# Collecting the sparse rows and the last projection as one stage, the norm factor applied to the product

**Trace summary.** How to read it: one execution, slowest core, us unless ns; L and a number is a source line. 1 busy time by engine, 2 the same in 40 slices (tenths; PEclk the granted TensorE clock), 3 DMA queues, 4 the chain that set the end, 5 groups by cost and what they waited for, 6 DMA issues and landing times. The chain is left out here.

```text
span 2859.9 us, 51511 instructions
## 1 busy us (share of the span) xinstructions
PE 2543.3 (89%) x20574; PEld 2150.3 (75%) x20574; DVE 1439.2 (50%) x3162; ACT 1040.3 (36%) x1840; POOL 881.7 (31%) x782
## 2 busy tenths in 40 slices
PE   7986887997857988899999888799999999999969
PEld 6985874884437968899999878577777777777748
DVE  3356434316544233398999745344444444444443
ACT  2132111225522111244444466444445444544431
POOL 0000000000000000010111644677777777777710
PEclk9998997997967999899999999999999999999979
DMA  3200003313012111255555444999999999999932
GB/s 121 86 30 23 4 5 102 121 64 113 28 45 82 62 64 43 84 182 187 184 187 183 141 158 175 338 354 342 342 342 348 352 338 353 347 343 346 342 118 71
DMA packets 206887, 511.24 MB, mean 179 GB/s; under 512 B 31938, under 2 KB 99010, under 8 KB 205186
## 3 DMA queue, kind: packets, MB, share of 16 engines
q1 hardware_dynamic: 150338, 340.04, 35.0%
q0 software_dynamic: 56320, 167.98, 16.1%
HBM read 463.49 MB, written 48.56 MB: 179 GB/s over the span
## 5 line engine op out<-in xcount | busy, mean ns | idle before, releaser
L2368 POOL TENSOR_TENSOR wide<-wide,sif 128x2048 f32<-128x2048 f32 (+1 forms) x10 | 52.7, 5266 | 1544.6 <-DVE wide L2484 1544.6
L2618 POOL DMA_INDIRECT dots<-dots,place x320 | 366.8, 1146 | 125.7 <-issue 96.0
L2622 POOL DMA_INDIRECT v_row<-in_peer_v,expert x320 | 364.0, 1138 | 97.5 <-issue 97.5
L2753 DVE TENSOR_TENSOR v_lo<-v_raw,v_hi 128x1024 fp32r<-128x1024 f32 x128 | 157.0, 1227 | 370.2 <-ACT v_hi L2702 370.2
L2233 PE MATMUL ps<-h_hi,u_hi 128*128 128x320 f32 x1024 | 322.1, 315 | 11.1 <-DVE u_lo L2390 11.1
L2233 PE MATMUL ps<-h_lo,u_hi 128*128 128x320 f32 x1024 | 317.9, 310 | 0.0
L2233 PE MATMUL ps<-h_hi,u_lo 128*128 128x320 f32 x1024 | 317.4, 310 | 0.0
L2644 PE MATMUL ps<-h_hi,u_hi 128*128 128x256 f32 x1024 | 298.7, 292 | 11.4 <-DVE u_lo L2748 11.4
L2644 PE MATMUL ps<-h_lo,u_hi 128*128 128x256 f32 x1024 | 290.5, 284 | 0.0
L2644 PE MATMUL ps<-h_hi,u_lo 128*128 128x256 f32 x1024 | 290.2, 283 | 0.0
L2644 PEld LDWEIGHTS ps<-h_hi,u_hi 128*128 128x128 f32 x1024 | 196.0, 191 | 85.6 <-issue 68.9
(11 more groups left out here) (490 smaller groups left out, 5223.0 us busy)
## 6 DMA issues: line engine op xcount, KB each, us to landing
u_raw<-in_peer_u SPq DMA_DIRECT2D x256, 512.0 KB
v_raw<-in_peer_v SPq DMA_DIRECT2D x128, 512.0 KB
dots<-dots SPq DMA_DIRECT2D x128, 160.0 KB, 1.8
g<-gate_matrix SPq DMA_DIRECT2D x32, 512.0 KB, 7.9
wt<-in_w_in SPq DMA_DIRECT2D x24, 512.0 KB, 3.6
pages<-in_cmp_pages SPq DMA_DIRECT2D x64, 128.0 KB, 2.0
kv_pages<-in_sel_pages SPq DMA_DIRECT2D x64, 128.0 KB, 2.0
wt<-in_w_zg SPq DMA_DIRECT2D x16, 512.0 KB, 3.6
```

The source lines that it names most:

```text
L2368: nc.gpsimd.tensor_tensor(hot4, hot4, which, ALU.mult).then_inc(numbered, 1)
L2618: nc.gpsimd.indirect_dma_start(dots[:, s:s + 1], None, dots_flat, bass.IndirectOffsetOnAxis(f.place[:, s:s + 1], 0)).then_inc(d_got[s % SL ...
L2622: nc.gpsimd.indirect_dma_start(v_row(s), None, v_rows, bass.IndirectOffsetOnAxis(f.expert[:, s:s + 1], 0)).then_inc(v_got[s % SLOTS], 16)
L2753: nc.vector.tensor_tensor(v_lo[:, j % 2], v_raw[:, j % RV], v_hi[:, j % 2].bitcast(F32), ALU.subtract).then_inc(v_parted, 1)
```

**Starting point.**

| | before |
|---|---|
| time, median of 3 runs | 2877.39 us (2876.46 to 2884.38) |
| the profiled execution's span | 2859.9 us |
| last product of the expert stage begins | at 2742.17 us |
| TensorE busy over the span | 2543.3 us (89%) |
| 2680 to 2700 us, in the expert stage: TensorE busy, granted clock, DMA share | 20.00 of 20 us, 1.00, 0.98 |
| ScalarE, weight tile rounded (`w_hi`, L2912), mean | 1052 ns |
| VectorE, weight tile's rest (`w_lo`, L2934), mean | 1219 ns |
| VectorE, product with the value (L2954), mean | 752 ns |
| VectorE, sum into x (L2956), mean | 758 ns |
| VectorE, add of the transposed rows to x (L2842, L2843), mean | 691 and 214 ns |
| VectorE, reciprocal of the factor (L192) | 3752 ns |

**Task.**

```python
x = x + merged @ lp['w_out']
x = x + peer_ffn(rmsnorm(x, lp['ffn_norm']), lp)
x = x + jax.nn.sigmoid(rmsnorm(x, lp['ple_norm']) @ lp['ple_w_gate']) * (p_l @ lp['ple_w_in'])

def rmsnorm(x, g):
    y = xf * lax.rsqrt(jnp.mean(xf * xf, -1, keepdims=True) + RMS_EPS)
    return (y * g).astype(x.dtype)
```

**Patch.**

`collect_stage` and `embed_stage` are replaced by one `finish_stage`. The first two blocks of 128 sparse rows are loaded in the expert stage once their stores have landed, and the last 64 rows at its end. ScalarE copies two of the four dense results. The split operand of the projection is now x times the gain, without the norm factor; the product of each tile is multiplied by `rs` on VectorE before the sigmoid. Tile 0 is multiplied between the transposes. Four split weight tiles are held instead of two, the value weights are loaded in one piece, the value products use one pair of banks and are copied to SBUF, and the last tile is finished in two halves. Of the removed stages, shown above, only the headings are repeated in the diff.

```diff
--- before.py
+++ after.py
@@ -2527,7 +2527,7 @@
             ch.link(nc.vector.tensor_copy(f.place[:], place[:]))
-def experts_stage(k, h, f, us):
+def experts_stage(k, h, f, us, ys, ys_in):
@@ -2547,6 +2547,8 @@
     stored_at = {j + 3: bs for j, bs in fetched.items()}
     taking = {j + 1: bs for j, bs in mixing.items()}
     last_step = max(NT - 1, max(taking))
+    collected_at = {(n + 1) * P // BT + 4: n for n in range(TX // P)}
     v_rows = k.d["peer_v"].rearrange("a p n -> (a p) n")
     dots_flat = k.dots_dram.rearrange("e (t o) -> (e t) o", o=1)
     h_hi, h_lo = h
@@ -2605,12 +2607,19 @@
                     sp.wait_ge(laid, 2 * b + 2)
                     sp.dma_start(k.y_dram[b * BT:(b + 1) * BT, :], rows[0:P:32, b % 2, :]).then_inc(stored[b % 2], 16)
+                    if b in collected_at:
+                        n = collected_at[b]
+                        for e in range(2):
+                            sp.wait_ge(stored[e], 16 * ((n + 1) * P // BT) // 2)
+                        sp.dma_start(ys[:, n], k.y_dram[n * P:(n + 1) * P, :]).then_inc(ys_in, 16)
                 if j and j % EG == 0 and j // EG - 1 + RG < NT // EG:
                     sp.wait_ge(gated, j)
                     load_g(j // EG - 1 + RG)
             for n in range(2):
                 sp.wait_ge(stored[n], 16 * NB // 2)
+            sp.dma_start(ys[0:TX % P, TX // P], k.y_dram[TX // P * P:TX, :]).then_inc(ys_in, 16)
         @block.gpsimd
         def _(pool):
@@ -2740,6 +2749,9 @@
                     round_v(j + 1)
                 if 0 <= j + 1 < NT:
                     gelu(j + 1)
+            act.wait_ge(down, NT)
+            for n in range(2, 4):
+                nc.scalar.activation(yd[:, 1, (n % 2) * 512:(n % 2) * 512 + 512], k.bank(n), ACT.Copy)
         @block.vector
         def _(dve):
@@ -2784,176 +2796,230 @@
                     part_v(j + 1)
                 gate_rows(j)
             dve.wait_ge(down, NT)
-            for n in range(4):
-                last = nc.vector.tensor_copy(yd[:, n // 2, (n % 2) * 512:(n % 2) * 512 + 512], k.bank(n))
-def collect_stage(k, us):
+            for n in range(2):
+                last = nc.vector.tensor_copy(yd[:, 0, n * 512:n * 512 + 512], k.bank(n))
+def finish_stage(k, h, us, ys, ys_in):
     nc = k.nc
     full, rest = TX // P, TX % P
+    RW = 4
     yd = us.tiles[:, 0:TD // P].rearrange("p n c t -> p n (c t)")
+    gate_pair = lambda n: (4, 0, 2)[n % 3]
+    value_after = {0: 0, 1: 1, 2: 2, 3: 3, 4: 4, 5: 5, 6: 7}
+    h_hi, h_lo = h
     with ExitStack() as ctx:
...
+        wt = k.sb(ctx, "wt", [P, RW, KD, P])
+        w_hi = k.sb(ctx, "w_hi", [P, RW, KD, P], F32R)
+        w_lo = k.sb(ctx, "w_lo", [P, RW, KD, P], F32R)
+        wv = k.sb(ctx, "wv", [P, KD, 2, P])
+        p = k.sb(ctx, "p", [P, 2, T])
+        values = k.sb(ctx, "values", [P, KD, T])
+        sig = k.sb(ctx, "sig", [P, 2, T])
         sums = SquareSums(k, ctx, 6)
...
+        w_in = k.sems(ctx, *[f"w_in{e}" for e in range(RW)])
+        (p_in, wv_in, turned, added, h_rounded, h_lowered, w_rounded, w_parted, valued, kept, multiplied, scaled, gated,
+         made, stored, chain) = k.sems(ctx, "p_in", "wv_in", "turned", "added", "h_rounded", "h_lowered", "w_rounded",
+                                       "w_parted", "valued", "kept", "multiplied", "scaled", "gated", "made", "stored", "chain")
         block = ctx.enter_context(nc.Block())
         @block.sync
         def _(sp):
...
+            def load_w(n):
+                sp.dma_start(wt[:, n % RW].rearrange("p c n -> p (c n)"), k.d["w_ple"][n][:, 0:KD * P]).then_inc(
+                    w_in[n % RW], 16)
+            load_w(0)
+            load_w(1)
+            sp.dma_start(p.rearrange("p c t -> p (c t)"), k.d["p"]).then_inc(p_in, 16)
+            sp.dma_start(wv.rearrange("p n c m -> p n (c m)"),
+                         k.d["w_ple"].rearrange("n p c -> p n c")[:, :, KD * P:]).then_inc(wv_in, 16)
+            load_w(2)
+            load_w(3)
+            for n in range(RW, KD):
+                sp.wait_ge(w_parted, n - RW + 1)
+                load_w(n)
+            for n in range(KD - 1):
+                sp.wait_ge(made, n + 1)
+                sp.dma_start(k.d["out_y"][n], k.x[:, n, :]).then_inc(stored, 16)
+            for s in range(2):
+                part = slice(s * TH, (s + 1) * TH)
+                sp.wait_ge(made, KD + s)
+                sp.dma_start(k.d["out_y"][KD - 1][:, part], k.x[:, KD - 1, part]).then_inc(stored, 16)
+            sp.wait_ge(stored, 16 * (KD + 1))
         @block.tensor
         def _(pe):
...
+            def turn(c):
+                if c >= 2:
+                    pe.wait_ge(added, c - 1)
                 cols = slice(c * P, (c + 1) * P)
...
+                b = 2 * (c % 2)
                 for n in range(TD // P):
                     nc.tensor.transpose(k.ps[:, b, n * P:(n + 1) * P], yd[:, n, cols], k.ident[:])
                 for n in range(full):
                     nc.tensor.transpose(k.ps[:, b, TD + n * P:TD + (n + 1) * P], ys[:, n, cols], k.ident[:])
                 nc.tensor.transpose(k.ps[:, b + 1, 0:rest], ys[0:rest, full, cols], k.ident[0:rest, 0:rest]).then_inc(turned, 1)
...
-def embed_stage(k, h, weights):
...
+            def gate(n, c, s):
+                for m, (lhs, r) in enumerate(three_passes(w_hi[:, n % RW, c, :], w_lo[:, n % RW, c, :], h_hi, h_lo)):
+                    mm = nc.tensor.matmul(k.bank(gate_pair(n) + s, TH), lhs, r[:, c, s * TH:(s + 1) * TH],
+                                          start=c == 0 and m == 0, stop=c == KD - 1 and m == 2)
+                return mm
             def value(n):
+                if n == 0:
+                    pe.wait_ge(p_in, 16)
+                    pe.wait_ge(wv_in, 16)
+                    pe.wait_ge(sums.mean, 1)
+                else:
+                    pe.wait_ge(kept, n)
                 for c in range(2):
                     for s in range(2):
...
+                        mm = nc.tensor.matmul(k.bank(6 + s, TH), wv[:, n, c, :], p[:, c, s * TH:(s + 1) * TH], start=c == 0,
+                                              stop=c == 1)
+                mm.then_inc(valued, 1)
+            def sum_and_gate(c):
+                sums.sum(pe, c)
+                if c == 0:
+                    pe.wait_ge(w_parted, 1)
+                pe.wait_ge(h_lowered, c + 1)
+                gate(0, c, 0)
+                mm = gate(0, c, 1)
+                if c == KD - 1:
+                    mm.then_inc(multiplied, 1)
+            pe.wait_ge(ys_in, 16 * (full + 1))
             for c in range(KD):
...
+                turn(c)
+                if c >= 2:
+                    sum_and_gate(c - 2)
+            sum_and_gate(KD - 2)
+            sum_and_gate(KD - 1)
+            for n in range(1, KD):
+                pe.wait_ge(w_parted, n + 1)
+                if n < 3:
+                    pe.wait_ge(added, KD - 2 + n)
+                else:
+                    pe.wait_ge(scaled, n - 2)
+                if n < KD - 1:
+                    for c in range(KD):
+                        gate(n, c, 0)
+                        mm = gate(n, c, 1)
+                        if n == 1 and c == 3:
+                            value(0)
+                        if n == 6 and c == 3:
+                            value(6)
+                    mm.then_inc(multiplied, 1)
+                    value(n if n < 6 else 7)
+                else:
+                    for s in range(2):
+                        for c in range(KD):
+                            mm = gate(n, c, s)
+                        mm.then_inc(multiplied, 1)
         @block.scalar
         def _(act):
             def high(n):
...
+                act.wait_ge(w_in[n % RW], 16 * (n // RW + 1))
+                if n >= RW:
+                    act.wait_ge(multiplied, n - RW + 1)
+                nc.scalar.activation(w_hi[:, n % RW], wt[:, n % RW], ACT.Copy).then_inc(w_rounded, 1)
+            def keep(n):
+                act.wait_ge(valued, n + 1)
+                nc.scalar.activation(halves(values[:, n, :]), k.pair(6), ACT.Copy).then_inc(kept, 1)
+            high(0)
+            for c in range(KD):
+                act.wait_ge(added, c + 1)
+                nc.scalar.activation(h_hi[:, c, :], k.x[:, c, :], ACT.Copy, scale=k.par("ple_norm", c)).then_inc(h_rounded, 1)
+                sums.square(act, c)
+                if c in (2, 4, 6):
+                    high(c // 2)
+            sums.root(act)
+            keep(0)
+            for n in range(KD):
+                s = n - (KD - 1)
+                if n < KD - 1:
+                    act.wait_ge(scaled, n + 1)
+                    nc.scalar.activation(sig[:, n % 2, :], sig[:, n % 2, :], ACT.Sigmoid).then_inc(gated, 1)
+                if n + RW < KD:
+                    high(n + RW)
+                if n + 1 < KD:
+                    keep(n + 1)
+            for s in range(2):
+                part = sig[:, (KD - 1) % 2, s * TH:(s + 1) * TH]
```

(52 more changed lines are left out.)

**After the run.** Run time went down by 0.81%.

| | before | after |
|---|---|---|
| time, median of 5 runs | 2877.39 us (2867.8 to 2885.69) | 2851.86 us (2849.59 to 2855.41) |
| ratio of times | | 0.9919, 95% interval 0.9900 to 0.9938 |
| the profiled execution's span | 2859.9 us | 2849.0 us |
| first product of the expert stage | 1804.9 us | 1817.0 us |
| last product of the expert stage begins | 2742.2 us | 2754.9 us |

The kernel became 25.5 us faster by the medians. The two spans differ by 10.9 us only, since the profiled execution of the changed kernel came 12.1 us later to the expert stage, through code that the change does not touch. The expert stage lasted 937.3 us before and 937.9 us after. The comparison that counts is the last line: 23.6 us less from the last expert product to the end. All experiments are read in that measure, each from one profiled execution.

A forecast was written before the change was run, and what follows sets the result against it. The last stage was taken as bound by TensorE once started: 2752 plus 17.5 and 6.4 gives 2776, plus 60.3 gives 2836, plus a tail of about 4 gives 2840.5 against 2859.9 us. Predicted time 2858 us, range 2847 to 2868.

The forecast's parts named there:

- The hole goes: Between sums of squares and projection: TensorE's second idle stretch, about 2770 to 2782 us, is removed; products follow at full clock.
- Little gain at the start: Last stage's start: rows come some 5 us earlier, but splitting the first weights stalls the transposes until about 2752 us.
- The tail of the last tile: End of the last stage: halving the last tile cuts the tail from 4.8 us to about 4.
- The end: End of the profiled span: about 2840.5 us against 2859.9, 19 us less.
- The row loads hide in the expert stage: Expert stage: the two early row loads, 1 MB, should hide behind TensorE.
- The slower side: Merged phase, following tiles: clock stays 0.50, costing some 24 us; row loads delay experts 4 us; about 2886 us; slower 0.02.

**Why the prediction was right in the main and off at the start.**

The measured time is 2851.86 us. The main cause of the gain is that TensorE no longer stands still, and no longer slows down, between the sums of squares and the projection, because the norm factor is applied to the product. In the kernel before this hole was 12.3 us, and the first two tiles behind it took 16.9 us where they take 12.8 at the full clock (0.7 us of it a second wait for split weights). With everything of the change kept except the factor's place, TensorE waited 7.8 us, the clock fell to 0.50 once more, and the end came 9.7 us later. This is the largest single part of the 23.6 us, not the whole.

The 23.6 us from the last expert product to the end (117.7 to 94.1 us) divide by the runs as follows. The runs start from different kernels and each stage is read from one execution, so these are not exact shares.

| part | shown by | us |
|---|---|---|
| factor on the product | changed kernel with the factor put back on the operand | 9.7 |
| sparse rows early | changed kernel with the rows late: 6.1; kernel before with the rows early: 6.3 | 6.1 |
| first weights early | kernel before with the weights requested one stage earlier; the hole shrank by 2.6 us, and 0.7 us came from rows that happened to arrive sooner | 3.2 |
| four split tiles, three pairs of banks, last tile in halves | what is left over; not run alone | 4.6 |
| sum | | 23.6 |

For the remainder of 4.6 us the traces show three pieces, 4.1 us together: the wait of 1.5 us ahead of the third tile is gone, the tail fell from 4.8 to 4.1 us, and the hole that is left with the factor on the operand is 7.8 us with four split tiles ready, against 9.7 us where the weights were only requested early. That the buffers and banks cause them is argued from the order of the work, not shown by a run.

Point by point:

- The hole goes: right. It was forecast that tile 0 would run between the transposes and the next tiles at once behind it, at the full clock. The merged phase and the rest took 24.0 and 61.0 us, together 85.1 us against 84.2 forecast; 0.68 us of the difference is the wait ahead of the first sum.
- Little gain at the start: wrong, and the largest miss. The forecast took three transposes for blocked by the weights' split on VectorE, put the stage's effective start at 2752 us, and so gave the early rows next to nothing. The start is 2747.1 us on the same scale (2759.83 less the 12.7 us by which the profiled execution was late). The split holds up the second addition, but no transpose before the fourth needs it; the first three overlap the transfer, and TensorE lost only 0.68 us, ahead of the first sum of squares, which waited for ScalarE to round the weights first. With the rows requested late the end came 6.1 us later. The transfer and the transposes were added where they run side by side.
- The tail of the last tile: right, 4.1 us against about 4.
- The end: forecast 2840.5 us on the scale of the kernel before, measured 2836.3. It is the miss at the start, 4.9 us, less some 0.8 us by which the two phases were set too low.
- The row loads hide in the expert stage: in line with the traces, but not separated from variation. The expert stage took 937.3 us before, 937.9 us in the changed kernel with the loads, and 942.1 us with them taken out of it again.
- The slower side, TensorE kept at the lower clock through the merged phase: it did not happen. TensorE had almost no gaps there: in the chain of waits its work follows without a break from the first sum on. The granted clock was 0.50 from 2760 to 2765, 0.72 in the next 5 us, and 1.00 from 2770.
- The wait of 1.5 us ahead of the third tile was part of the time before but was not named in the forecast. It did not spoil the sum, because the time after was built up from the durations of what remained.

The forecast was 19 us less, the traces show 23.6, the medians 25.5, and the ratio of 0.9919 stands for 23.3. These differences are smaller than the interval, which reaches from 17.8 to 28.8 us (2877.39 us times 0.0062 and times 0.0100). The intervals are this wide because single runs of one kernel lie far apart, with the rows requested late from 2842.29 to 2868.75 us.

That idle time also costs clock is what the Trainium skill says, in "TensorE: Matmul & The Clock Gate", Part 1: "the default state is throttled, and activity releases the throttle." The traces agree: the granted clock was 0.50 after 12.3, 7.8 and 4.5 us of idleness, and with the factor put back on the operand about 3 us lost in the products that follow.

The 4.5 us that TensorE still waits for the rows begin with the last store, whose completion the following load awaits 1.85 us. The Trainium skill, "DMA: Bandwidth & Descriptors", Latency and other measured facts, speaks of a fixed cost of about 2 us for a DMA, most of it the receipt from memory. The trace agrees with the size; how the 1.85 us divide it does not show.

**What to carry to other kernels.**

When a normalisation stands ahead of a projection, multiply by the factor behind the product: a factor per token commutes with the sum over channels, and root, reciprocal, scaling and splitting then run beside the products. The price is one more VectorE product per tile, hidden here but for 0.5 us at the end of the last tile. Not tried here was to keep the factor on the operand and to fill the 7.8 us with value products, which do not need it (1.94 us a tile). A transfer that ends a hole in the chain of waits is not the hole's size; ask what would end it next (here the weights ended 12.3 us of idleness, and without their wait 9.7 us remained). When a new stage waits for two things, let the engine's own work run against the slower one before adding them up.

**What the runs showed of the hardware that was not expected.**

- The expert stage took 937.3, 937.9, 942.1, 941.6, 942.0 and 943.2 us in the six profiled executions: before, after, and the four experiments in their order. Neither the row loads nor the change explains it, but the granted clock goes most of the way. Behind the first 30 us of the stage it fell below 1.00 and came back 1, 3, 5, 4, 4 and 3 times, each time beside 1.4 to 4.7 us in which TensorE stood still within 5 us. TensorE's busy time there was 888.2, 890.2, 893.8, 892.6, 893.4 and 890.9 us, some 1.4 us more for each fall; it stood still for 18.0 to 19.4 us in the first five and for 22.6 us in the last. Why the idle stretches differ from one execution to the next stays open. A difference of this size in a stage that keeps TensorE busy can't be read from one trace.
- In the changed kernel the granted clock fell to 0.50 with an idle stretch of 4.5 us and was at 1.00 again 8.0 us after the first transpose; with the rows requested late, after 11.8 us of idleness, 6.5 us after it.
- The reciprocal of 128 x 576 elements took 3.75 us on VectorE, where the other operations of that shape took 0.75 to 0.81 us. It is almost half of the 7.8 us hole of the kernel with the factor on the operand.
